# Six convolution input panels computed by seven block products, weights stationary, 128 tokens moving

### Which function is being tuned?

```python
def hybrid_mixer(h, w_in, ...):                 # h: 256 x 2048
    proj = h @ w_in                             # q 1024, k/v 2 x 128, dn_qkv 3072, z 1024, a and b 8 each
    sq, sk, sv, dn_qkv, dn_z, dn_a, dn_b = jnp.split(proj, cuts, axis=-1)
    attn_out = sliding_window_attention(rope(sq), rope(sk), sv, sinks)      # window of 128 keys, 16 heads
    dn_qkv = jax.nn.silu(causal_depthwise_conv(dn_qkv, conv_w))             # four taps along the tokens
    dq, dk, dv = jnp.split(dn_qkv, 3, axis=-1)
    dq, dk = l2norm(dq) * 128 ** -0.5, l2norm(dk)                           # per head of 128
    o = gated_delta_rule(dq, dk, dv, g, beta)
    ...
    return jnp.concatenate([attn_out, dn_out], axis=-1) @ w_out
```

### Which lines change?

Panels 3 to 8 take the seven-product form too, in both layers. In them the weight block (or its combination) is stationary, 128 x 128, and a block of 128 tokens (or a sum of such blocks) moves; products P5, P7, P4 and P3 swap their halves of a bank. GpSimd makes the weight combinations for them. ScalarE copies each panel's first product out of PSUM, VectorE adds the products up into SBUF (`collect_turned`), and the convolution reads its input from there instead of from PSUM. All six panels use banks 0 to 3. Panel 9's own order of products is dropped for the usual one. Some of ScalarE's work around the attention changes its place, and the copies stand among it.

```diff
--- before.py
+++ after.py
...
-    FAST = [1, 2, 9, 13]
+    FAST = [1, 2, 3, 4, 5, 6, 7, 8, 9, 13]
...
-    PAIR_OF_BANKS.update({i: (0, 1) if i % 2 else (2, 3) for i in range(3, 9)})
-
-    FAST_BANKS = {1: (1, 2, 3, 6), 2: (0, 1, 2, 3), 9: (0, 1, 2, 3), 13: (2, 3, 0, 1)}
+
+    FAST_BANKS = {1: (1, 2, 3, 6), 13: (2, 3, 0, 1)}
+    FAST_BANKS.update({i: (0, 1, 2, 3) for i in range(2, 10)})
 
     PRODUCTS = [("P1", 0, 0), ("P2", 1, 0), ("P6", 1, 1), ("P5", 2, 0), ("P7", 2, 1), ("P4", 3, 1), ("P3", 3, 0)]
     FIRST_IN_BANK = ("P1", "P2", "P5", "P4")
+    TURNED = list(range(3, 9))
+    SWAPPED = ("P5", "P7", "P4", "P3")
...
             for l in range(depth):
+                pool.wait_ge(combined_ready.sem, combined_ready.at(l, 4 * 4 * 2))
                 for f in range(2, N_FAST):
...
-                    if kind == "dn":
-
-                        for c in range(4):
-                            m = pe.matmul(b[c // 2][:, (c % 2) * T:(c % 2 + 1) * T],
-                                          w[:, kk, c * P:(c + 1) * P], xT[:, k, :],
-                                          start=(k == 0 and c % 2 == 0), stop=(k == KC - 1),
-                                          skip_group_check=True)
-                            if c == 0 and kk == 0:
-                                settle(m)
-                            if k == KC - 1 and c == 1:
-                                m.then_inc(proj_done.sem, 1)
-                    else:
-                        lhs = mixT if kind == "out" else xT
-                        for t in tiles:
-                            m = pe.matmul(b[t][:, 0:width], lhs[:, k, t * P:(t + 1) * P],
-                                          w[:, k if kind == "kv" else kk, 0:width], start=(k == 0), stop=(k == KC - 1))
-                            if t == tiles[0] and kk == 0:
-                                settle(m)
-                            if k == KC - 1 and t == 0:
-                                m.then_inc(proj_done.sem, 1)
+                    lhs = mixT if kind == "out" else xT
+                    for t in tiles:
+                        m = pe.matmul(b[t][:, 0:width], lhs[:, k, t * P:(t + 1) * P],
+                                      w[:, k if kind == "kv" else kk, 0:width], start=(k == 0), stop=(k == KC - 1))
+                        if t == tiles[0] and kk == 0:
+                            settle(m)
+                        if k == KC - 1 and t == 0:
+                            m.then_inc(proj_done.sem, 1)
...
-                        if i in (9, 13) and name in ("P1", "P5"):
-                            pe.wait_ge(proj_read.sem, proj_read.at(l, (6 if i == 9 else 8) + (name == "P5")))
+                        if 3 <= i <= 9 and name == "P1":
+                            pe.wait_ge(fast_copied.sem, fast_copied.at(l, f))
+                        if 3 <= i <= 9 and name in ("P2", "P5", "P4"):
+                            pe.wait_ge(fast_read.sem, fast_read.at(l, 3 * f - 2 + ("P2", "P5", "P4").index(name)))
+                        if i == 13 and name in ("P1", "P5"):
+                            pe.wait_ge(proj_read.sem, proj_read.at(l, 2 + (name == "P5")))
...
+                    if i in TURNED and name in SWAPPED:
+                        half = 1 - half
                     o = bank[FAST_BANKS[i][at]][:, half * HW:(half + 1) * HW]
                     for a in range(2):
-                        mm = pe.matmul(o, lhs[:, a, :], rhs[:, a, :], start=(j == a == 0 and name in FIRST_IN_BANK),
-                                       stop=(j == 3 and a == 1), skip_group_check=True)
-                        if name == "P1" and a == 0:
-                            settle(mm)
+                        begins, ends = j == a == 0 and name in FIRST_IN_BANK, j == 3 and a == 1
+                        if i in TURNED:
+                            for b in range(2):
+                                cols = slice(b * P, (b + 1) * P)
+                                mm = pe.matmul(o[:, cols], rhs[:, a, cols], lhs[:, a, :], start=begins and b == 0,
+                                               stop=ends, skip_group_check=True)
+                                if name == "P1" and a == b == 0:
+                                    settle(mm)
+                        else:
+                            mm = pe.matmul(o, lhs[:, a, :], rhs[:, a, :], start=begins, stop=ends,
+                                           skip_group_check=True)
+                            if name == "P1" and a == 0:
+                                settle(mm)
                     if name == "P4":
...
-                    if i == 9:
-                        early = [(j, name) for j in range(2) for name in names[:3]] + [(2, "P1"), (2, "P2")]
-                        units = early + [(j, name) for j in range(2) for name in names[3:]] + units[16:]
...
-                panel(3, 0, 8)
+                fast_panel(3, 0, 14)
                 turn_q(1)
-                panel(3, 8)
-
+                fast_panel(3, 14)
+
+                fast_panel(4, 0, 4)
...
-                    k_step(4, h)
-                    k_step(4, h + 1)
-                panel(5)
+                    fast_panel(4, 4 + h // 2 * 3, 7 + h // 2 * 3)
+                fast_panel(5)
...
-                panel(6, 0, 4)
+                fast_panel(6, 0, 10)
                 pe.wait_ge(probs_ready.sem, probs_ready.at(l, 1))
-                owing = list(range(4, KC))
...
-                    for _ in range(2 if i < 3 else 1):
-                        k_step(6, owing.pop(0))
-                assert not owing
+                    fast_panel(6, 10 + 2 * i, 12 + 2 * i)
                 pe.wait_ge(pt_read.sem, pt_read.at(l, n_q))
-                panel(7, 0, 3)
+                fast_panel(7, 0, 6)
                 square_sums(0)
-                panel(7, 3, 10)
+                fast_panel(7, 6, 18)
                 spread_norms(0)
-                panel(7, 10)
+                fast_panel(7, 18)
...
-                panel(8)
+                fast_panel(8)
...
                 silu(1)
+                copy_first(3)
...
+                    if h == 11:
+                        copy_first(4)
                 act.activation(sink_e[:, :, :], sink_e[:, :, :], ACT.Exp).then_inc(exp_done.sem, 1)
-                for n in range(2, 6):
-                    silu(n)
+                silu(2)
+                silu(3)
...
+                    if h == 8:
+                        silu(4)
+                        silu(5)
+                    if h == 11:
+                        copy_first(5)
                 norms(0)
                 silu(6)
                 silu(7)
+                copy_first(6)
...
+                copy_first(7)
...
+                def turned_at(f):
+                    return region_cd[:, f % 2 * 1024:f % 2 * 1024 + 5 * T]
+
+                def collect_turned(f):
+
+                    _, b, c, d = (bank[n] for n in FAST_BANKS[FAST[f]])
+                    first = first_product[:, :].rearrange("p (b t) -> p b t", b=2)
+
+                    def corners(lo, apart):
+
+                        v = turned_at(f)[:, lo * P:(lo + 2 * apart) * P].rearrange("p (a x t) -> p a x t", a=2, t=P)
+                        return v[:, :, 0:3:2, :]
+
+                    outer, inner = corners(0, 5), corners(1, 3)
+
+                    def two(x):
+                        return x[:, :].rearrange("p (a b t) -> p a b t", a=2, b=2)
+
+                    dve.wait_ge(fast_copied.sem, fast_copied.at(l, f + 1))
+                    dve.wait_ge(fast_done.sem, fast_done.at(l, 4 * f + 2))
+                    tt(outer, two(b), bc(first, 1, 2), ALU.add).then_inc(fast_read.sem, 1)
+                    dve.wait_ge(fast_read.sem, fast_read.at(l, 3 * f + 1))
+                    dve.wait_ge(fast_done.sem, fast_done.at(l, 4 * f + 3))
+                    s.link(tt(inner, two(c), bc(outer[:, 1], 1, 2), ALU.add))
+                    tt(outer[:, 1], two(c)[:, 1], inner[:, 0], ALU.add).then_inc(fast_read.sem, 1)
...
                     tt(inner, two(d), inner, ALU.add).then_inc(fast_read.sem, 1)
...
-                    i = 3 + p
                     for b in range(2):
                         n = 2 * p + b
-                        dve.wait_ge(proj_done.sem, done_at(l, i, b))
                         if n >= 2:
                             dve.wait_ge(silu_done.sem, silu_done.at(l, n - 1))
                         chunk = w * n_dn + half * HALF + 2 * b
-                        ps = bank[PAIR_OF_BANKS[i][b]]
+                        ps = turned_at(FAST.index(3 + p))[:, 2 * b * T:2 * (b + 1) * T]
...
+                collect_turned(2)
                 conv(0)
 
                 for h in range(n_q):
...
+                collect_turned(3)
...
                 conv(1)
+                collect_turned(4)
...
+                collect_turned(5)
                 conv(3)
                 normalise(0)
+                collect_turned(6)
                 conv(4)
...
+                collect_turned(7)
                 conv(5)
```

(33 more changed lines are left out.)

### Where does the old version spend its time?

How to read it: one execution, slowest core, us unless ns; L and a number is a source line. 1 busy time by engine, 2 the same in 40 slices (tenths; PEclk the granted TensorE clock), 3 DMA queues, 4 the chain that set the end, 5 groups by cost and what they waited for, 6 DMA issues and landing times.

```text
span 1967.6 us, 27093 instructions
## 1 busy us (share of the span) xinstructions
PE 1922.2 (98%) x11373; PEld 1183.3 (60%) x11373; DVE 701.6 (36%) x1395; ACT 293.9 (15%) x595; POOL 107.8 (5%) x182
## 2 busy tenths in 40 slices
PE   8999999999999999999999999999999999999996
PEld 7888886666644444444388888866666444444442
DVE  5444335543602111011483534345535021111015
ACT  1104220110111011111111232101102111101111
POOL 3000040013000000000000000400220000000001
PEclk9999999999999999999999999999999999999999
DMA  7434342227999999999944333422189999999997
GB/s 247 150 123 134 116 160 89 65 67 292 377 404 399 421 424 412 430 427 424 394 152 150 129 129 129 138 79 86 65 346 372 410 410 421 425 414 430 428 422 277
DMA packets 124636, 539.42 MB, mean 274 GB/s; under 512 B 14704, under 2 KB 19312, under 8 KB 85360
## 3 DMA queue, kind: packets, MB, share of 16 engines
q1 hardware_dynamic: 124528, 537.86, 69.9%
HBM read 535.73 MB, written 2.10 MB: 273 GB/s over the span
## 4 chain that ended last, share of the span: by engine, by line
PE 88%; DMA 5%; DVE 5%; issue 1%; ACT 0%; SPq 0%; DVEq 0%
PE bank L1549 20%; PE bank L957 17%; PE bank L1594 10%; PE bank L968 9%; PE bank L1016 9%; PE bank L1435 6%; DMA region_b<-in_w_up_dram 4%; PE bank L1287 3%; PE bank L1050 3%; PE bank L1491 1%; PE bank L1447 1%; PE bank L1449 1%; DMA x_t<-in_w_down_dram 1%; PE bank L883 1%; PE bank L1163 1%
## 5 line engine op out<-in xcount | busy, mean ns | idle before, releaser
L957 PE MATMUL bank<-x_t,ring 128*128 128x256 f32 x1536 | 342.6, 382 | 0.0
L957 PEld LDWEIGHTS bank<-x_t,ring 128*128 128x128 f32 x1536 | 288.4, 190 | 48.8 <-issue 11.2
L2481 DVE TENSOR_TENSOR region_a<-bank,region_a 128x512 f32<-128x512 f32 x16 | 17.1, 1067 | 545.0 <-PE bank L1549 545.0
L1594 PE MATMUL bank<-ring,region_a 128*64 128x512 f32 x496 | 149.9, 602 | 0.3 <-DMA x_t<-in_w_down_dram 0.3
L1435 PEld LDWEIGHTS bank<-prob_t,x_nat 128*128 128x128 f32 x1024 | 117.9, 192 | 37.9 <-issue 37.3
L1435 PE MATMUL bank<-prob_t,x_nat 128*128 128x128 f32 x1024 | 127.1, 280 | 0.0
L968 PE MATMUL bank<-ring,mix_acc 128*128 128x512 f32 x256 | 121.3, 604 | 1.4 <-ACT mix_acc L1791 1.4
L1549 PE MATMUL bank<-ring,region_a 128*64 128x512 f32 x368 | 121.6, 595 | 0.0
L2497 DVE SCALAR_TENSOR_TENSOR y_lo<-bank,slot_gate,y_hi 128x512 fp32r<-128x512 f32 x64 | 48.0, 750 | 175.5 <-ACT y_hi L1847 171.1
L1549 PE MATMUL bank<-region_b,prob_t 128*64 128x512 f32 x368 | 97.2, 624 | 10.2 <-DMA region_b<-in_w_up_dram 10.2
L1549 PE MATMUL bank<-region_b,region_a 128*64 128x512 f32 x384 | 101.6, 597 | 0.0
(11 more groups left out here) (440 smaller groups left out, 2548.5 us busy)
## 6 DMA issues: line engine op xcount, KB each, us to landing
ring<-in_w_in_dram SPq DMA_DIRECT2D x80, 1024.0 KB, 5.0
ring<-in_w_down_dram SPq DMA_DIRECT2D x38, 1024.0 KB, 13.5
ring<-in_w_down_dram SPq DMA_DIRECT2D x18, 2048.0 KB, 13.5
ring<-in_w_gate_dram SPq DMA_DIRECT2D x34, 1024.0 KB, 9.2
ring<-in_w_out_dram SPq DMA_DIRECT2D x32, 1024.0 KB, 5.1
ring<-in_w_up_dram SPq DMA_DIRECT2D x24, 1024.0 KB, 12.9
region_b<-in_w_up_dram SPq DMA_DIRECT2D x24, 1024.0 KB, 14.4
region_b<-in_w_gate_dram SPq DMA_DIRECT2D x12, 2048.0 KB, 17.5
```

The costliest lines, as they stand in the source:

```text
L957: m = pe.matmul(b[c // 2][:, (c % 2) * T:(c % 2 + 1) * T], w[:, kk, c * P:(c + 1) * P], xT[:, k, :], start=(k == 0 and c % 2 == 0), stop=( ...
L1594: m = pe.matmul(bank[4 + c][rows, :], hid_t[:, f, rows], weights(n + e)[:, c * PANEL:(c + 1) * PANEL], start=(f == 0), stop=(f == FC - 1))
```

### How fast was the old version?

| | |
|---|---|
| time, median of 3 runs | 1969.96 us (1968.98 to 1971.09) |
| span of the profiled execution | 1967.6 us |
| TensorE matmul (PE) busy | 1922.2 us, 98% |
| VectorE (DVE) busy | 701.6 us, 36% |
| ScalarE (ACT) busy | 293.9 us, 15% |
| GpSimd (POOL) busy | 107.8 us, 5% |
| chain of work that ended last | PE 88%, DMA 5%, DVE 5%, issue 1% |

### What was predicted before the run?

TensorE's matmuls were taken to bound the kernel while panels 3 to 8 run. 1970 us, less 42 us for twelve shorter panels, plus 6 us of waits, gave 1934 us, range 1926 to 1950 us.

### Did it help?

Slower: a run takes 1.5% more time than it did.

The changed kernel takes 1999.07 us (median of 4 runs, 1997.52 to 2001.84) against 1969.47 us for the kernel before on the same chip: 1.0150 times as long, with a 95% interval of 1.0135 to 1.0164. It is 29.6 us slower, where 36 us less were forecast.

A forecast was written before the change was run, and what follows sets the result against it.

The forecast's parts named there:

- TensorE's gain: Panels 3 to 8: 224 instructions of 0.108 us make 24.3 us a panel, 3.5 us less; times twelve, 42 us.
- GpSimd's own pace: Weight combinations: four operations of 1.33 us per piece, 5.3 us, off the path within the 6.1 us TensorE takes per piece.
- The step that failed: Convolution behind each panel: only a later start, about 1 us for the last one; no extra length priced for its instructions.
- 3 us per layer: TensorE's waits at the square sums and where scores and probabilities meet the convolutions: 3 us per layer, 6 us in all.
- additions of 0.69 us ... in time DVE has: Collecting on VectorE: additions of 0.69 us, mostly while later products run, off the path.
- The last convolution: Ahead of the square sums: starts about 1 us later after its panel; TensorE waits about 1 to 1.5 us more per layer.
- The rival: GpSimd's operations beside VectorE's SBUF traffic take 1.8 us, not 1.33; panel 28.8 us, total 1987 us; slower overall 0.05.

### Why was the prediction wrong?

**The main cause.** GpSimd now combines the weights of these panels, and the convolution now reads its input from SBUF; together they make VectorE's short instructions wait for GpSimd's. A panel's convolution takes 14.4 us instead of 7.0, and TensorE waits 41 us for what follows the convolutions. Behind most of these waits its granted clock stays for some us at 1.2 instead of 2.4 GHz, which cost 8.1 us in the first layer. With GpSimd's operations left out for panels 3 to 9 (the output is then not the right one; the number of expert turns was held) the same kernel took 1939.5 us instead of 1999.07, so 60 us are due to them. Between the profiles of these two, TensorE is idle 39 us more (87.3 against 48.5) and busy 21.5 us longer for the same 12525 instructions (1910.2 against 1888.7), which is the 60 us. The change is therefore 29 us faster without the contention and 30 us slower with it. (The run without GpSimd's operations lacks panel 9's too, which the kernel before has; TensorE's weight loads wait only 3.2 us for GpSimd there.)

**Which half of it does it.** Neither alone. With the same amount of GpSimd work added to the kernel before, whose convolution reads PSUM, the time was 1969.54 us (ratio 1.0004), its taps 478 ns as ever. With the input in SBUF and no GpSimd work beside it, in the run of 1939.5 us, the taps took 480 ns too. With both, in the old order of panels, it was 2028.61 us.

**TensorE's gain: right in kind, a little too large.** The prediction took 0.108 us for a 128-column instruction, from six in a row, so 24.3 us a panel and 42 us in all. The last of these panels in the first layer took 25.1 us, 0.112 us for each of the 224 instructions, which is 2.8 us less than the plain one and 33 us for twelve. Of the 42 us, 9 were never there; a step read from six instructions was carried to 224. The run without GpSimd's operations bears out the 33: TensorE was busy 33.5 us less than in the kernel before, and idle 3 us more, where 6 us had been allowed for waits.

**GpSimd's own pace: right.** Its four operations per piece were put at 5.3 us, within TensorE's 6.1 us. They took 1.36 to 1.40 us each on average, 5.5 us, and TensorE never waited for them.

**The step that failed: the convolution was left at its old length, and 3 us per layer were allowed for waits.** The prediction added only the collecting to VectorE's work ("additions of 0.69 us ... in time DVE has") and let the convolution start a little later. The additions did cost that: they have an input in PSUM and took 0.69 us each. But the convolution's own instructions, whose input the change moves from PSUM to SBUF with GpSimd busy beside them, were put at no extra cost, without a reason. They took 89 us more in all (173.0 against 83.8). The last convolution was said to start about 1 us later and so to cost TensorE 1 to 1.5 us. It took 13.3 us instead of 7, and the wait was 6.6 us; with GpSimd's operations left out it took 6.9 us, and the wait was 0.2 us. In place of 3 us per layer there were 19 and 22 us of waits, and behind them the low clock, 8 us in the first layer.

**The rival was the right collision with the wrong victim.** The strongest way to slower was GpSimd slowed from 1.33 to 1.8 us by VectorE's traffic. GpSimd hardly slowed on average; VectorE's short instructions did, by a factor of two to three (a tap from 0.48 to 0.8 to 1.04 us, the multiplication by the first tap from 0.35 to 1.02 us, both with the input in SBUF). The two outcomes differ in what waits: not the weight combinations but everything behind a convolution. The first layer of the kernel before could not show this for the convolution: its input lay in PSUM, and its GpSimd work for panel 9 ran from 254.6 to 267 us, when VectorE stood idle, and from 280 us on met a reciprocal and products with an input in PSUM.

### What carries over to other kernels?

Before moving work to GpSimd, list VectorE's instructions of that stretch that have all their inputs in SBUF, and price the short ones at two to three times their length; here those with an input in PSUM kept their price. Moving an operand from PSUM to SBUF is not neutral where GpSimd runs beside it. A duration read from rows in which the other engine is idle is a price for that case only. When an experiment changes values, count the instructions of every part whose work depends on the data before reading its total.

### What did the runs show of the hardware?

**Which VectorE instructions GpSimd holds up.** Those with two inputs in SBUF (the taps, rope, the scaling of the probabilities), and also the multiplication by one tap, with one SBUF input and a scalar per partition: two of them took 0.62 us alone and up to 2.47 us beside GpSimd in the lines shown. Not held up: taps with an input in PSUM, and the maximum over SBUF, as the first of these two timelines shows, from the changed kernel, with GpSimd busy for 5.75 of the 7 us from 146 to 153 us; the second, from the run without GpSimd's work for panels 3 to 8, has the same 4.41 us.

```profile
148.40 4.41 DVE L2170 TENSOR_REDUCE mx<-region_a 128x16 f32<-128x4096 f32 x1
```

```profile
141.48 4.41 DVE L2176 TENSOR_REDUCE mx<-region_a 128x16 f32<-128x4096 f32 x1
```

The Trainium skill's page "GPSIMD Engine Reference", section "8. Key points", says that GpSimd shares its SBUF interfaces with VectorE, with contention for instructions "in a 2-port perf mode or with two SBUF inputs". The runs agree for two SBUF inputs (taps 0.48 us alone, 0.8 to 1.04 beside GpSimd). Whether the multiplication by one tap ran in a 2-port mode, no trace here says; without GpSimd beside it, it was shorter from SBUF (0.35 us) than from PSUM (0.48 us).

**How long.** The delay goes by GpSimd's instructions rather than by the size of VectorE's. Timeline of the changed kernel, VectorE and GpSimd together:

```profile
153.45 1.26 POOL L656 TENSOR_TENSOR ring<-ring 128x512 f32<-128x512 f32 x1
153.57 1.19 DVE L2173 TENSOR_TENSOR sink_e<-sinks,mx 128x32 f32<-128x32 f32 x1
...
177.26 1.63 POOL L653 TENSOR_TENSOR ring<-ring 128x512 f32<-128x512 f32 x1 [2.25 <-PE bank L1011]
177.69 5.49 DVE L2181 TENSOR_TENSOR region_a<-region_a,row_sum 128x4096 f32<-128x4096 f32 x1
178.97 5.34 POOL L655 TENSOR_TENSOR ring<-ring 128x512 f32<-128x512 f32 x1
```

A subtraction on 32 elements per partition, 0.19 us long without GpSimd, took 1.19 us and ended at 154.76 us, when GpSimd's instruction (to 154.71) had ended. A scaling of 4096 elements per partition, 4.42 us long alone, took 5.49 us, so it lost about as much: it ended at 183.18 us, 4.3 us after GpSimd's instruction (to 178.89). The last line shows GpSimd losing. Its next subtraction, else about 1.3 us long, took 5.34 us and ended at 184.31 us, 1.1 us after the scaling. In the second layer the scaling kept its 4.42 us and GpSimd's subtraction beside it took 5.38 us. Here, then, whichever of the two started later had to wait for the end of the other's instruction. Cutting GpSimd's instructions in two gave back 22 of the 60 us. Why that was not more, and why GpSimd's subtractions lost so little to the short taps, these runs do not show.

**The clock.** After TensorE had idled for 2.3 us or more, its granted clock stood at the lower level in the stretches shown above, with matmul instructions at twice their distance: eight of 128 columns took 1.91 us there and 1.06 us at the full clock. A wait of 4.4 us cost about 2.3 us more behind it. After an idle time of 1.1 us that ended at 172.4 us (1.00 from 172 to 176 us), and after one of 2.3 us that ended at 197.4 us, the clock did not fall (1.00 from 197 to 201 us), so in these rows the length of the wait alone does not tell whether the clock falls.
